# Spare TensorE products in six waits of a two-layer decoder step

**Profiler page.** One profiled execution on the slowest core, in us unless ns is written; L12 is line 12 of the kernel. 1 busy time (PEld: TensorE's weight loads), 2 busy tenths in 40 slices (PEclk: granted clock), 3 DMA queues, 4 the chain that ended last, 5 costly groups with the idle time before them and its releaser, 6 DMA issues.

```text
span 1592.9 us, 24340 instructions
## 1 busy us (share of the span) xinstructions
PE 1521.7 (96%) x8493; PEld 1315.3 (83%) x8493; DVE 1291.0 (81%) x1591; ACT 1102.5 (69%) x1390; POOL 26.7 (2%) x45
## 2 busy tenths in 40 slices
PE   6999899998899779999999999999999999999996
PEld 6888899998788758888888888888888888888885
DVE  4634666666855768999999999999999999999995
ACT  5435644445645737788788788788788788788884
POOL 0000000000001000000000000000000000000000
PEclk9999999999899979999999999999999999999998
DMA  8432655563534547999999999999999999999991
GB/s 330 155 119 77 185 186 186 211 238 108 213 129 148 192 172 266 371 385 345 377 383 340 376 380 341 376 384 340 376 380 351 373 376 348 374 379 344 381 370 56
DMA packets 54448, 455.01 MB, mean 286 GB/s; under 512 B 6976, under 2 KB 7176, under 8 KB 22128
## 3 DMA queue, kind: packets, MB, share of 16 engines
q1 hardware_dynamic: 47888, 423.74, 69.9%
q0 software_dynamic: 3952, 20.55, 3.7%
q10 hardware_dynamic: 2544, 9.86, 1.6%
HBM read 443.51 MB, written 10.62 MB: 285 GB/s over the span
## 4 chain that ended last, share of the span: by engine, by line
PE 80%; issue 13%; DVE 5%; ACT 1%; DMA 1%; POOL 0%; DVEq 0%; SPq 0%; ACTq 0%; POOLq 0%
PE bank L577 23%; PE bank L578 23%; PE bank L579 23%; PE bank L1207 1%; PE bank L1168 1%; PE bank L572 1%; DVE state L2413 1%; PE bank L696 1%; DVE wlo L1866 1%; DMA ring<-in_w_in 1%; PE bank L604 0%; ACT whi L1305 0%; PE bank L605 0%; PE bank L608 0%; DVE arena L2270 0%
## 5 line engine op out<-in xcount | busy, mean ns | idle before, releaser
L2550 DVE TENSOR_TENSOR wlo<-ring,whi 128x1024 fp32r<-128x1024 f32 x672 | 807.9, 1222 | 55.2 <-ACT whi L1779 13.0
L1779 ACT ACTIVATE whi<-ring 128x1024 fp32r<-128x1024 f32 x672 | 712.3, 1065 | 184.1 <-PE bank L579 182.3
L577 PE MATMUL bank<-whi,high 128*128 128x512 f32 x1344 | 531.7, 396 | 0.0
L579 PE MATMUL bank<-whi,low 128*128 128x512 f32 x1344 | 524.9, 391 | 0.0
L578 PE MATMUL bank<-wlo,high 128*128 128x512 f32 x1344 | 524.3, 390 | 0.0
L579 PEld LDWEIGHTS bank<-whi,low 128*128 128x128 f32 x1344 | 252.8, 188 | 53.6
L577 PE MATMUL bank<-high,whi 128*128 128x264 f32 x936 | 276.0, 295 | 20.8 <-DVE wlo L1866 12.7
L577 PEld LDWEIGHTS bank<-whi,high 128*128 128x128 f32 x1344 | 253.0, 188 | 51.2 <-issue 0.3
L578 PEld LDWEIGHTS bank<-wlo,high 128*128 128x128 f32 x1344 | 253.2, 188 | 50.6
L578 PE MATMUL bank<-low,whi 128*128 128x264 f32 x936 | 270.0, 288 | 0.0
L579 PE MATMUL bank<-high,wlo 128*128 128x264 f32 x936 | 269.6, 288 | 0.0
(11 more groups left out here) (373 smaller groups left out, 1095.5 us busy)
## 6 DMA issues: line engine op xcount, KB each, us to landing
ring<-in_w_moe SPq DMA_DIRECT2D x224, 1536.0 KB, 8.5
ring<-in_w_in SPq DMA_DIRECT2D x25, 1024.0 KB, 5.3
ring<-in_w SPq DMA_DIRECT2D x22, 1024.0 KB, 4.8
ring<-in_w SPq DMA_DIRECT2D x7, 1536.0 KB, 6.6
ring<-in_w_out SPq DMA_DIRECT2D x4, 1536.0 KB, 6.4
state<-in_state ACTq DMA_DIRECT2D x1, 4096.0 KB, 13.3
arena<-vrows POOLq DMA_DIRECT2D x8, 512.0 KB, 5.6
o_Cs<-state POOLq DMA_DIRECT2D x1, 4096.0 KB, 12.2
```

Source lines behind the costliest of these rows:

```text
L577: pe.matmul(out, xh, wh, start=start, stop=False)
L579: return pe.matmul(out, xl, wh, start=False, stop=stop)
L1779: A_(whi[:, g % NSPLIT, :], ring[:, s % RING, (g % 3) * D:(g % 3 + 1) * D], ACT.Copy).then_inc(whi_ready, 1)
L2550: V.tensor_tensor(wlo[:, g % NSPLIT, :], ring[:, s % RING, (g % 3) * D:(g % 3 + 1) * D], whi[:, g % NSPLIT, :].bitcast(F32), ALU.subtract) ...
```

**Starting point.**

| | before |
|---|---|
| time, median of 3 runs | 1592.01 us (1591.88 to 1594.26) |
| profiled execution: time, span | 1594.92 us, 1592.9 us |
| granted TensorE clock, mean over the span | 0.975 |
| TensorE matmul busy | 1521.7 us (96%), 8493 instructions |
| VectorE busy | 1291.0 us (81%) |
| ScalarE busy | 1102.5 us (69%) |
| DMA, mean over the span | 286 GB/s |

**Task.**

```python
def _layernorm(x, g, b):
    xf = x.astype(F32)
    mu = jnp.mean(xf, -1, keepdims=True)
    var = jnp.mean(jnp.square(xf - mu), -1, keepdims=True)
    return ((xf - mu) * lax.rsqrt(var + EPS) * g.astype(F32) + b.astype(F32)).astype(x.dtype)

def _moe(x, w_router, w1, w3, w2):
    logits = (x @ w_router).astype(F32)
    top_v, top_i = lax.top_k(logits, TOP_K)
    top_w = jax.nn.softmax(top_v, axis=-1)
    gate = jnp.sum(jax.nn.one_hot(top_i, N_EXPERTS, dtype=F32) * top_w[..., None], axis=-2)
    y = jnp.zeros(x.shape, F32)
    for e in range(N_EXPERTS):
        y = y + gate[..., e:e + 1] * _swiglu(x, w1[e], w3[e], w2[e]).astype(F32)
    return y.astype(x.dtype)

# _trunk, layer 0 (even), then layer 1 (odd):
x = _layernorm(ALPHA * x + _even_mixer(x, ...), ln1_g[0], ln1_b[0])             # normalisation 0
x = _layernorm(ALPHA * x + _swiglu(x, w1, w3, w2), ln2_g[0], ln2_b[0])          # normalisation 1
# _odd_mixer ends with its head norm, the gate and the second output projection (y @ w_out)
x = _layernorm(ALPHA * x + _odd_mixer(x, ...), ln1_g[1], ln1_b[1])              # normalisation 2
x = _layernorm(ALPHA * x + _moe(x, ...), ln2_g[1], ln2_b[1])                    # normalisation 3
```

**Modification.**

`spin` issues products whose results nobody reads: each starts and ends its own sum in a bank that the next job on it overwrites. They take rounded tiles that are in SBUF already. The first group of each place is issued when its bank is free; the next ones wait for steps of the other engines on the way (the variance, the reciprocal deviation, the routing difference, the head deviation, the free banks). In all there are 101: 16 in each of the three normalisations, 16 ahead of the ranks, 16 ahead of the gather and 21 ahead of the second output projection.

```diff
--- before.py
+++ after.py
@@ -592,10 +592,25 @@
                                            n == 0, n == KD - 1)
                     done(mm)
 
+            def spin(out, times, stationary, moving):
+
+                for _ in range(times):
+                    pe.matmul(out, stationary, moving, start=True, stop=True)
+
+            def spin_on_tile(out, times, g):
+
+                spin(out, times, whi[:, g % NSPLIT, 0:P], whi[:, g % NSPLIT, P:P + N])
+
             def projection_by_inputs(first, last, stage):
 
                 outs = [job(tiles[g][2])[:, 0:N] for g in range(first, last)]
                 pe.wait_ge(low_ready, last)
+                n = stage - 2
+                spin_on_tile(outs[0], 6, first)
+                pe.wait_ge(var_ready, n + 1)
+                spin_on_tile(outs[0], 5, first)
+                pe.wait_ge(rstd_ready, n + 1)
+                spin_on_tile(outs[0], 5, first)
                 hi, lo = Xin[stage]
                 for c in range(KD):
                     w = slice(c * P, (c + 1) * P)
@@ -851,6 +866,15 @@
 
             def out_projection(first, stage, n):
 
+                if n == 2:
+                    pe.wait_ge(low_ready, first + 1)
+                    out = bank[J[("mix", 2, 0)] % 8][:, 0:N]
+                    pe.wait_ge(bank_free[J[("mix", 2, 0)] % 8], J[("mix", 2, 0)] // 8)
+                    spin_on_tile(out, 8, first)
+                    pe.wait_ge(stds_ready, 1)
+                    spin_on_tile(out, 8, first)
+                    pe.wait_ge(y1_ready, 1)
+                    spin_on_tile(out, 5, first)
                 projection(first, first + 3, stage)
                 shift_sum(n)
                 projection(first + 3, first + KD - 1, stage)
@@ -1117,7 +1141,13 @@
             out_projection(TOUT1, 4, 2)
 
 
-            out = job("lgT")[0:NE, 0:N]
+            out = job("lgT")
+            spin(out[:, 0:N], 6, Xh[:, 0, 0:P], Xh[:, 1, :])
+            pe.wait_ge(var_ready, 3)
+            spin(out[:, 0:N], 5, Xh[:, 0, 0:P], Xh[:, 1, :])
+            pe.wait_ge(rstd_ready, 3)
+            spin(out[:, 0:N], 5, Xh[:, 0, 0:P], Xh[:, 1, :])
+            out = out[0:NE, 0:N]
             for k in range(KD):
                 pe.wait_ge(x_ready, 2 * KD + k + 1)
                 mm = pe.matmul(out, wrout[:, k, :], X[:, k, :], start=(k == 0), stop=(k == KD - 1))
@@ -1140,8 +1170,11 @@
             done(mm)
             turned_tokens(1)
             turned_tokens(2)
+            out = job("rank")
+            spin(out[:, 0:N], 10, Xh[:, 0, 0:P], Xh[:, 1, :])
+            pe.wait_ge(route1, 1)
+            spin(out[:, 0:N], 6, Xh[:, 0, 0:P], Xh[:, 1, :])
             pe.wait_ge(sel_ready, 1)
-            out = job("rank")
             for t in range(3):
                 for s in range(t + 1):
                     mm = pe.matmul(out[:, t * NE:(t + 1) * NE], con_("before") if s == t else ones, sel[:, s, :],
@@ -1264,8 +1297,12 @@
                     begin(j + 1)
                 scatter(j, last)
 
+            spare_bank = J[("xt", 0, 0)] % 8
+            wait_bank(spare_bank)
+            spin(bank[spare_bank][:, 0:N], 10, Xh[:, 0, 0:P], Xh[:, 1, :])
             for b in range(8):
                 wait_bank(b)
+            spin(bank[spare_bank][:, 0:N], 6, Xh[:, 0, 0:P], Xh[:, 1, :])
             gather_first()
             pick(0, FIRST_SLOT_BANK)
             for _ in range(NSPLIT):
```

**Estimate beforehand.** TensorE's clock, at half after waits, was taken as the bound. Router 12.0, normalisations 1.0 and 0.5, second output projection 1.0 sum to 14.5 us: 1577.5 us, 8 times in 10 between 1573 and 1587 us.

**After the run.** New time over old: 0.9957, so close to no change.

| | before | after |
|---|---|---|
| time, median (16 runs each) | 1592.99 us (1591.15 to 1594.72) | 1586.68 us (1580.11 to 1590.91) |
| profiled execution: time, span | 1594.92, 1592.9 us | 1583.72, 1581.7 us |
| granted clock, mean over that span | 0.975 | 0.985 |

The ratio of the times is 0.9957, with a 95% interval of 0.9944 to 0.9971: faster by 6.8 us, between 4.6 and 8.9 us. That is under half of the 14.5 us forecast. The executions of the changed kernel also lie 10.8 us apart, those of before 3.6 us, and they follow the clock: the three shortest (1580.11, 1580.20 and 1581.50 us) have a mean granted clock of 0.988, 0.988 and 0.987 over their span, the three longest (1590.68, 1590.70 and 1590.91 us) of 0.980, 0.980 and 0.979. So the profiled execution, at 1583.72 us, is one of the better ones.

A forecast was written before the change was run, and what follows sets the result against it.

The forecast's parts named there:

- a second figure: At the router: if the gather's small float32 products let the clock fall again, about 5 us remain, 1587 us.
- the early places: Normalisations 0 and 1 and the second output projection: clock stays at 1.00, counted as 1.0, 0.5 and 1.0 us.
- that the spares hold the clock at the router: Rank products, gather and first expert products stay at clock 1.00, giving back 1.8, 7.5 and 2.7 us, sum 12.0 us.
- half-filled waits: In six waits, 101 spare products fill the gaps about half; the clock was expected to stay at 1.00 behind them.
- The strongest way to slower: Spares miss the clock, take 0.2 us each; a third outlasting their waits adds 7 us, 1599 us; slower 0.04.
- The term for the gather: At the router: the gather's 48 products, 15.03 us, give back 7.5 us at twice the clock.
- the limit by ScalarE: Early normalisations: ScalarE, busy 2.00 of 2.00 us making inputs, limits gains to 1.0 and 0.5 of 2.7 and 1.7 us.

**Why the forecast gain was twice the measured one.**

The prediction was 1577.5 us, 14.5 us faster, and 12.0 of those were to come from the router: the spare products would keep TensorE's clock at 1.00, so the rank products, the gather and the first expert products would run at twice their speed. Measured: 1586.68 us against 1592.99, 6.8 us faster by the ratio (4.6 to 8.9). The time lies just within the stated range of 1573 to 1587 us, but the size was wrong. The prediction had a second figure, 1587 us if the gather's small float32 products let the clock fall again. The measured time is next to it, in part by luck: the clock fell already in the rank products ahead of the gather, the gather kept it up where it ran at 1.00, and the early places gave more than was counted.

**The step that failed: that the spares hold the clock at the router.** With spares at the router alone the kernel was 5.4 us faster (3.5 to 7.5) and not 12.0. In none of the three traced executions of the change did they hold the clock throughout. In the profiled execution of the change (1583.72 us) the clock fell in the rank products at some 572 us, rose in the gather and fell again at 589.4 us in the first expert's products; the gather took 9.16 us instead of 15.03, and from the first rank product to the first expert product it was 16.98 us instead of 22.21. In another execution (1587.75 us) it fell at 569.8 us and stayed at half for 27.3 us, as long as before; the gather took 14.89 us, that stretch 22.54 us, and nothing was gained there. In a third (1584.53 us) the gather took 8.40 us and the stretch 15.43 us. The lost clock at the router is the main cause of the shortfall.

It is only a part of the 10.8 us between the shortest and the longest execution, neither of which was traced. In these three traces the rank products also begin at 571.04, 568.34 and 573.50 us, with some 24, 17 and 34 us of half clock ahead of 546 us, most of it at waits that have no spares.

With 23 spares more at the router (a longer group ahead of the ranks, some between the gather's products and some behind them) the clock was at 1.00 from the ranks to the first expert's products in the profiled execution, that stretch took 15.03 us, and the median was 1579.26 us, 11.5 us faster than before by the ratio (7.8 to 15.0). So a clock held at the router is worth much more than the change got; what the change does is hold it too seldom. The forecast 14.5 us lies inside that interval, but its parts don't match: in the profiled execution the stretch from the ranks to the first expert product gave 7.2 us, and 7.8 us were there ahead of it. Which of the three additions did it was not tried.

**Why half-filled waits were not enough.** The forecast began from a clock at half after each wait of some microseconds. That is so at most of the six waits, but behind the 3.59 us ahead of the router's logits the clock was at 1.00 before the change. And it gave no reason why a wait filled to about a half would leave the clock at 1.00. A busy TensorE did not by itself bring the clock back: without the spares ahead of the gather TensorE was busy 14.94 of 15 us in the gather, and the clock stayed at 0.50 throughout. The Trainium skill ("TensorE: Matmul & The Clock Gate", "What's actually happening") says that "the default state is throttled, and activity releases the throttle"; in this trace TensorE was active by its busy share for all of those 15 us, and the throttle was not released. In the kernel before, the clock stayed at half through the gather's short float32 products (48 instructions of 313 ns) and rose 5.5 us into the rounded products behind them. Once the clock was up, the same gather ran at 1.00 for 7 to 8 us in the better executions. What decides between the two stays open.

**Spares that outlast their wait.** The strongest way to slower was told as this: spares at half clock take twice as long and hold up what follows. It happens, but it is small. The 16 ahead of the gather took 3.87 us at half clock and ended some 1.8 us after the gather's matrix was ready. With these 16 left out the kernel took 1586.10 us, no different from the change. Against the 21.15 us from the first rank product to the first expert product in its trace, the change's three traces have 16.98 and 15.43 us, where the clock rose, and 22.54 us, where it didn't. So in these traces they save 4 to 6 us or cost 1.4 us.

**The term for the gather was a little too large.** Half of 15.03 us was taken, 7.5 us; at full clock the 48 instructions took 8.40 us, so at best 6.6 us come back, not 7.5. Why not half stays open.

**The early places were sized too small.** The two early normalisations and the second output projection were put at 1.0, 0.5 and 1.0 us, because ScalarE and VectorE were busy there. With spares at these three alone the kernel was 6.0 us faster (4.1 to 8.0). The step that failed is the limit by ScalarE: in normalisation 0, TensorE did 18 products in 2 us instead of 11 with ScalarE busy 2.00 of 2.00 us in both, so ScalarE wasn't what held it back. By that kernel's trace the first products behind normalisation 0, normalisation 1 and the wait of the second output projection, and the router's, come at 184.68, 389.31, 523.80 and 559.58 us, before at 185.37, 391.73, 527.62 and 564.79 us: leads of 0.7, 2.4, 3.8 and 5.2 us. The first 0.7 us were there ahead of any spare. Normalisation 0 added 1.7 us, normalisation 1 some 0.8 us up to the end of its projection, and the second output projection 1.4 us; the 0.6 us that are left came between the last two, where the clock fell for 3.4 us instead of 6.8 at a wait that has no spares. So the three places gave 3.9 us in that trace, not 2.5.

**A fall that costs nothing, and gains that don't add.** In all six traces with spares at the early places the clock fell at a wait of 2.9 us for VectorE's residuals, ahead of the last tile of the second output projection, where in neither trace without them it did; half clock then lasts 3.4 us, of which 2.8 us have products in the change's profiled execution. Halving those gives 1.4 us, but nothing was lost: from the end of that wait to the router's logits it is 10.54 us in the change, and 10.55 us with spares at the router alone, where the clock stayed at 1.00. In three of the six traces the clock also fell for 3.4 us among the spares ahead of that projection, so they didn't always hold it there either. The gains don't add: the early places alone gave 6.0 us, the router alone 5.4 us (3.5 to 7.5), both together 6.8 us (4.6 to 8.9). Why is not shown; the fall at the wait of 2.9 us doesn't explain it.

**What half clock is worth.** The profiled executions of before and after, one of the longest of its kernel and one of the shorter of the other, differ by some 32 us of half clock over their span (79.6 against 47.5 us, from mean clocks of 0.975 and 0.985), and by 11.2 us of span. The same page of the Trainium skill ("Terms") puts the penalty at half of the time at half clock; an estimate by it is 16 us. The traces give less. Part of that time has no products: summed over stretches of half a microsecond, 62.6 us of half clock have products before and 35.0 us after, which halves to 13.8 us. The rest was not traced to a place, but half clock can cost next to nothing where TensorE then waits for another engine anyway: with spares at the early places alone the router's logits ran at half clock, 6.65 us in all, the wait for VectorE behind them shrank from 3.53 to 1.68 us, and the rank products came 11.49 us behind the first logits instead of 11.40.

**What to carry to other kernels.**

Spare products can keep TensorE's clock up through a wait, but count the half clock left in several executions, not in one trace: here the same program had its gather in 8.40 or in 14.89 us. A half fill here bought under half of the gain. Filling the wait further, and the stretch of small products behind it too, gave 11.5 us, though one of its six executions was still at 1589.69 us. Spares that outlast their wait at half clock stand on the path just when the clock has been lost, 1.8 us here; sizing them to end in time even then was not tried. And look whether the half clock costs anything: where TensorE had to wait for VectorE next, it cost 0.1 us or nothing here.

**What the runs showed of the hardware.**

The clock fell with little idle time before it: in the change's profiled execution it fell near 572 us, when TensorE had been idle for one wait of 1.30 us since 568.7 us, and again at 589.4 us, when it had last been idle for 0.57 us, behind the end of the gather and the small products after it. And it did not fall at a longer wait, of 3.59 us, ahead of the router's logits of the kernel before, while behind the same wait of 3.59 us in the kernel with spares at the early places alone it was at 0.50. In the same way a wait of 2.88 us ahead of the last tile of the second output projection left it at 1.00 before, and one of 2.89 us at half in the changed kernel. The length of a wait alone did not tell.
